# Reordering three stretches of a token-mixing and MLP kernel: late loads, the first low-rank products, and the entry to the last stage

**Profile.** How to read it: one execution, slowest core, us unless ns; L and a number is a source line. 1 busy time by engine, 2 the same in 40 slices (tenths; PEclk the granted TensorE clock), 3 DMA queues, 4 the chain that set the end, 5 groups by cost and what they waited for, 6 DMA issues and landing times.

```text
span 1107.0 us, 15385 instructions
## 1 busy us (share of the span) xinstructions
PE 1082.7 (98%) x5062; PEld 865.0 (78%) x5062; DVE 827.3 (75%) x1071; ACT 509.5 (46%) x819; POOL 307.6 (28%) x281
## 2 busy tenths in 40 slices
PE   8999999999999999999999999999999999999995
PEld 4578888877888888787888888888778888888883
DVE  4887868636444987699877777877987777777776
ACT  5656533355624312576666666666422222222234
POOL 1000006386201344013232323323322232222223
PEclk9999999999999999999999999999999999999998
DMA  9523331101013555216866575668745854764504
GB/s 367 216 101 109 114 115 39 39 20 39 20 38 133 228 192 208 76 76 242 306 226 262 218 279 227 245 251 289 294 165 221 341 198 178 307 273 179 230 1 152
DMA packets 58896, 199.74 MB, mean 180 GB/s; under 512 B 5600, under 2 KB 6880, under 8 KB 58336
## 3 DMA queue, kind: packets, MB, share of 16 engines
q1 hardware_dynamic: 58848, 199.11, 48.0%
HBM read 139.32 MB, written 59.77 MB: 180 GB/s over the span
## 4 chain that ended last, share of the span: by engine, by line
PE 49%; DVE 3%; issue 1%; ACT 1%; POOL 0%; DVEq 0%; ACTq 0%; POOLq 0%
PE ob L1343 13%; PE main L1385 13%; PE sm L1343 10%; PE sm L1385 8%; PE ob L1385 6%; DVE XR L2590 1%; DVE slot L2421 1%; DVE stage_last L2471 0%; POOL XR L913 0%; DVE stage L2471 0%; DVE XR L2657 0%; DVE t_tmp L2455 0%; DVE slot L2416 0%; DVE t_tmp L2464 0%; POOL raw L891 0%
## 5 line engine op out<-in xcount | busy, mean ns | idle before, releaser
L930 PE MATMUL main<-a_hi,w_hi 128*128 128x512 f32 x376 | 125.7, 415 | 0.0
L1343 PE MATMUL ob<-h_sum,slot 128*128 128x512 f32 x504 | 122.7, 392 | 0.0
L1797 ACT ACTIVATE slot<-raw 128x512 fp32r<-128x512 f32 x80 | 50.2, 631 | 157.1 <-PE main L1385 75.2
L930 PE MATMUL main<-a_lo,w_hi 128*128 128x512 f32 x376 | 116.7, 391 | 0.0
L930 PE MATMUL main<-a_hi,w_lo 128*128 128x512 f32 x376 | 116.2, 390 | 0.0
L1343 PEld LDWEIGHTS ob<-h_sum,slot 128*128 128x128 f32 x504 | 94.7, 188 | 21.5 <-DVE slot L2416 0.3
L2590 DVE SCALAR_TENSOR_TENSOR XR<-main,mods,XR 128x512 f32<-128x512 f32 x112 | 83.4, 749 | 32.1 <-PE main L1385 30.3
L930 PEld LDWEIGHTS main<-a_hi,w_lo 128*128 128x128 f32 x376 | 70.6, 188 | 15.6
L930 PEld LDWEIGHTS main<-a_lo,w_hi 128*128 128x128 f32 x376 | 70.6, 188 | 15.6
L930 PEld LDWEIGHTS main<-a_hi,w_hi 128*128 128x128 f32 x376 | 66.9, 188 | 17.8 <-issue 5.8
L1385 PE MATMUL main<-t_even,slot 128*128 128x512 f32 x336 | 79.3, 392 | 0.0
(11 more groups left out here) (354 smaller groups left out, 2485.1 us busy)
## 6 DMA issues: line engine op xcount, KB each, us to landing
hidden_kept<-stage SPq DMA_DIRECT2D x98, 512.0 KB, 4.0
raw<-wstream SPq DMA_DIRECT2D x60, 512.0 KB, 4.1
t_even<-hidden_kept SPq DMA_DIRECT2D x56, 512.0 KB, 6.0
raw<-wstream SPq DMA_DIRECT2D x16, 1024.0 KB, 6.1
stage<-hidden_kept SPq DMA_DIRECT2D x21, 512.0 KB, 5.5
stage_last<-hidden_kept SPq DMA_DIRECT2D x21, 512.0 KB, 6.2
wmod<-wm SPq DMA_DIRECT2D x4, 2048.0 KB, 23.4
mbuf<-wm SPq DMA_DIRECT2D x16, 512.0 KB, 4.0
```

Source lines behind the costliest of these rows:

```text
L930: ins = pe.matmul(main[:, bank, half * HALF:(half + 1) * HALF], w[:, slot, k, :], x[:, half * HALF:(half + 1) * HALF], start=begin, stop=end)
L1343: ins = pe.matmul(hid_bank(acc, odd), slots1[j][:, w, kp, :], parts[x][:, kp, :], start=PARTS[j][3] and kp == 0 and m == 0, stop=kp == KP ...
L1797: act.activation(slots2[j][:, 0, :, :, :], operand(s, j), ACT.Copy).then_inc(w2_hi, 1)
```

**Old kernel.**

| what | value |
|---|---|
| time, median of 3 runs (lowest to highest) | 1108.77 us (1108.65 to 1111.1) |
| the profiled execution's own time, and its span | 1108.77 us, 1107.0 us |
| busy: TensorE / VectorE / ScalarE / GpSimd | 98% / 75% / 46% / 28% |
| granted TensorE clock, mean | 0.994 |
| longest TensorE waits | 3.1 us at the start, 2.5 us for `hid` (L1844) in pair 2 |
| one read into the residual (L2590, 128x512) | 0.75 us |
| one low part (L2416 or L2471 alone, 128x512) | 0.68 us |

**Reference program.**

```python
mix = jnp.concatenate([y_gla, y_conv, y_pool], axis=-1) @ w_out      # 1024 x 1024 weights
x = x + g1 * mix                                                     # g1, sh2, sc2, g2 from adaln(c, w_mod, b_mod)
h2 = modulate(x, norm2_w, sh2, sc2)
return x + g2 * (jnp.square(jax.nn.relu(h2 @ w_mlp1)) @ w_mlp2)      # D_FF = 4096, 1024 tokens
```

**Change tried.** Three places are reordered; no instruction is added or taken away.

1. Sync engine: the late modulation loads and the tiles of the output projection change places. Before, tile T_OUT+4 was issued after late load 5; now it is issued after late load 9, and each of the following tiles comes behind the two late loads of its turn.
2. Pair 2: ScalarE's copy of the first product (`copy_out(2, 0, 0)`) is moved behind the operands of pair 0, and waits until VectorE has made all seven of their low parts (`t_lo` 7, before 1); four operands of pair 1 are made ahead of `first_out`, before two. VectorE makes the low part of the last sum (`sum_low(3)`) and other low parts ahead of the first `add_out`.
3. Entry to the last stage: VectorE makes more of the low parts (`w2_low`, `t_low`) ahead of the reads 1, 2, 3 and 4 of the first half chunk.

```diff
@@ sync @@
             load_tile(T_OUT + 3)
             sp.dma_start(X[:, 4:8, :], xt[4:8].rearrange("k p n -> p k n")).then_inc(x2_loaded[1], 16)
-            for i in range(4, 6):
-                load_late(i)
-            load_tile(T_OUT + 4)
-            for i in range(6, 10):
+            for i in range(4, 8):
                 load_late(i)
...
-            for t in range(T_OUT + 5, T_MLP + 2):
-                load_tile(t)
+            for t in range(T_OUT + 4, T_MLP + 2):
                 for i in range(2 * (t - T_OUT), min(2 * (t - T_OUT) + 2, NLATE)):
                     load_late(i)
+                load_tile(t)
@@ scalar, pair 2 @@
             plain_hidden(1, 1)
-
-            act.wait_ge(t_sum, 1)
-            act.wait_ge(t_lo, T_AT[0] + 1)
-            copy_out(2, 0, 0, ACC_A, 0, 0, 0)
             w1_high(2, 4, 0, True)
             t_high(0, 0, 5, "first")
             t_high(0, 0, 4, "first")
+            w1_high(2, 5, 0, True)
             t_high(0, 0, 6, "first")
-            w1_high(2, 5, 0, True)
-            for j in T_ORDER[:2]:
+            act.wait_ge(t_lo, NPART)
+            copy_out(2, 0, 0, ACC_A, 0, 0, 0)
+            for j in T_ORDER[:4]:
                 t_high(1, 1, j, "plain")
             first_out(2, 0)
-            act.wait_ge(t_lo, NPART)
             copy_out(2, 0, 1, ACC_A, 2, 0, 1)
-            t_high(1, 1, 1, "plain")
-            t_high(1, 1, 2, "plain")
             t_high(1, 1, 5, "plain")
@@ vector, pair 2 @@
             w1_low(2, 4, 0)
+            sum_low(3)
             t_low(0, 0, 5)
+            t_low(0, 0, 4)
+            w1_low(2, 5, 0)
+            t_low(0, 0, 6)
             add_out(2, 0, 0, ACC_B, 1, 0, 0)
-            t_low(0, 0, 4)
-            t_low(0, 0, 6)
-            sum_low(3)
-            w1_low(2, 5, 0)
@@ vector, entry to the last stage @@
             t_low(last_pair, 1, 5, "last")
-            read(0, 0, 1)
             t_made(last_pair, 1, 4)
             w2_low(0, 0, 4)
             t_low(last_pair, 1, 4, "last")
-            read(0, 0, 2)
+            read(0, 0, 1)
             w2_low(0, 0, 5)
             t_low(last_pair, 1, 6, "last")
             w2_low(0, 0, 6)
-            read(0, 0, 3)
             w2_low(1, 1, 0)
-            read(0, 0, 4)
-            w2_low(1, 1, 1)
-            w2_low(1, 1, 2)
-            for j in range(5, NPART):
+            for j in range(2, NPART):
                 read(0, 0, j)
-                w2_low(1, 1, 2 * j - 7)
-                w2_low(1, 1, 2 * j - 6)
+                w2_low(1, 1, j - 1)
+            w2_low(1, 1, NPART - 1)
```

**Estimate beforehand.** TensorE, busy for 98% of the span, was taken as the bound, so reordering costs only where it waits. Output projection 1.0 + pair 2 3.7 + last stage 1.5 = 6.2 us slower, 1115.0 us; range 1112.0 to 1118.0 us.

**Effect.** Run time went up by 0.58%.

The changed kernel takes 1115.88 us (median of 5 runs, 1115.26 to 1117.95) against 1110.06 us before (5 runs, 1108.65 to 1111.1): a ratio of 1.0058, 95% interval 1.0047 to 1.0069. The medians differ by 5.8 us; the ratio, which goes by 22 runs of the changed kernel, says about 6.4 us slower. The prediction was 1115.0 us.

What follows compares the result with a forecast made beforehand.

Steps and rivals of the forecast that it cites:

- The late tile of the output projection: Output projection: tile T_OUT+4, issued at about 393.1, is ready at about 406; TensorE wants it at 405.1; cost about 1 us.
- The first copy waits for all low parts of pair 0: Pair 2: low parts ready near 512.5 us, copy at 513.1, so product 2, before at 507.54, waits 5.6 us.
- The second copy near 519.3 us: Pair 2: product 4 waits for this copy, behind four operands of pair 1 and a ReLU and square, near 519.3.
- product 3 near 522.2 us: Pair 2: product 3 starts near 522.2 in place of 518.55, absorbing the old 2.50 us wait.
- its upper end: Top of the range, 1118.0 us: the long idle stretch in pair 2 might also cost some clock.
- Net of pair 2: Pair 2: net cost 3.7 us, with product 3 starting near 522.2 in place of 518.55.
- The old waits are absorbed: Pair 2's old 2.50 us wait is absorbed, and the last stage's 0.84 us wait at 803.79 goes away.
- Entry to the last stage: Last stage: reads 1 and 2 come about 2.5 us later, products 3 and 4 wait, TensorE falls 2.4 us behind; net 1.5 us.

**Why the prediction was right, and where its terms were off.**

The main cause of the measured outcome: in the third pair of hidden blocks (pair 2) two copies of ScalarE, which free a bank that later TensorE products add into, were put behind work that waits for other engines, the first copy behind weight parts that need a sum of GpSimd, the second behind two operands that need sums of VectorE. TensorE then stood idle for 6.6 us and ran most of its next product at half clock (4.78 us in place of 2.97). With pair 2 alone changed the kernel was 4.0 us slower (ratio 1.0041), and with pair 2 put back and the rest left changed 2.2 us slower (ratio 1.0022), against 1.0058 for the whole.

**The late tile of the output projection, forecast 1 us.** Right. A weight tile is issued behind four more loads, at 393.48 us, lands 7.0 us later, is split in 5.8 us, and TensorE waits 0.91 us for it. The kernel has fallen back by 1.15 us at the end of that stage. The later tiles did not make it wait, as forecast.

**The first copy waits for all low parts of pair 0, forecast a wait of 5.6 us.** The wait came and was 1 us longer, 6.62 us, but the chain to it was another. The forecast added up VectorE's work, ready near 512.5 us, and took the weight parts of product 3 as there when wanted. In fact ScalarE stood 5.03 us for GpSimd's sum that they are made of, which took 5.58 us in place of 1.61. With those parts moved behind the copy VectorE's low parts were ready at 510.8 us and the wait was 3.99 us. So VectorE's work was put too long and GpSimd's sum left out; that the two nearly offset is luck.

**The second copy near 519.3 us, product 3 near 522.2 us.** Both too early: less the 1.57 us that the kernel was late on entering the pair, the second copy ended at 520.9 us and product 3 started at 524.5 us. The second copy was late because the first was, and because two of VectorE's low parts in between took 2.30 us beside a sum of GpSimd, in place of 1.28. For product 3 the term that was left out of the sum is the clock. After the wait product 2 ran for most of its time at a granted clock of 0.50 (1.2 GHz) and took 4.78 us, not 2.97. The prediction had the clock only as its upper end. With 26 matmuls into an unused bank put into the wait the clock stayed at 1.00 (2.4 GHz) and product 2 took 3.06 us; the kernel's median was 1.1 us lower, which is within the intervals.

**Net of pair 2, forecast 3.7 us.** The two traces give 5.8 us, the timed runs 4.0 us by the medians and 4.6 us by the ratio. The traces' 5.8 us is over the timed cost because the old order of pair 2, which it is held against, is not always 19.4 us long. In a second trace with that order the third copy was waited for 3.7 us, not 2.50, the clock fell to 0.50 behind the wait, and the pair took 22.0 us. So the term was under the traces by what was left out (GpSimd's sum and the clock), and near the timed cost partly by luck: what it was to be held against was in some executions longer than the one trace showed.

**The old waits are absorbed.** Right, for the 2.50 us wait in pair 2 and for the 0.84 us wait in the last stage; both are gone from the trace after.

**Entry to the last stage, forecast 2.4 us behind and 1.5 us net.** Right: products 3 and 4 waited 0.95 and 1.70 us for the delayed reads, where there had been 0.47 us, product 4 started 2.4 us later, and the net was 1.27 us. One term was smaller: the first of the two delayed reads came 1.8 us later and not 2.5, the second 2.4 us.

**What the forecast did not see.** It told the pair as one chain: the first copy, then the second behind it. They are two. With pair 2 alone changed but the first copy put back at its early place, the kernel was no better (1115.34 us, ratio 1.0056): product 2 did not wait at all, and product 4 waited 6.48 us for the second copy, at which ScalarE arrives late because two more operands ahead of it need VectorE's sums. VectorE's new order alone cost nothing (ratio 0.9993). So over VectorE's new order ScalarE's late second copy is enough for the loss. Whether it is over VectorE's old order, and whether the late first copy would be enough with the second at its old place, was not tried.

The granted clock was 0.50 in the product behind the waits of 6.48 us (pair 2 alone changed) and 3.99 us (weight parts moved behind the copy), and 1.00 behind the 2.50 us wait of before. With pair 2 put back it was 1.00 through a wait of 3.68 us and fell to 0.50 a microsecond after TensorE had resumed. The Trainium skill ("TensorE: Matmul & The Clock Gate", section "What's actually happening") has the array at 1.2 GHz when idle and at 2.4 GHz when busy. The traces agree on the two levels; the last case shows that the fall can also come late, when TensorE is busy again.

**What to carry to other kernels.**

On an engine that works in order, an instruction that frees a buffer for the bottleneck engine should stand ahead of instructions that wait for a third engine; here, with the first copy back in its place and two operands that wait for VectorE ahead of the second, a copy of 0.58 us, the kernel was still 6.2 us slower (ratio 1.0056), no better than with both copies late (1.0041, the intervals overlap). Before one late release is blamed, look for the next one behind it: product 4 waited 6.48 us as soon as product 2 did not. And where a forecast has TensorE idle for several microseconds, put the matmuls after it at the lower clock into the sum (here 1.8 us for twelve of them), then ask how much of that is hidden under the next wait.

**What the runs showed of the hardware.**

GpSimd and VectorE hold each other up, and which one is slow can turn on a small gap. GpSimd's sum took 1.61 us where VectorE had a gap of 0.23 us beside it, and VectorE's operation then took 1.48 us in place of 0.68; rows of the kernel with VectorE's order alone changed:

```profile
507.48 1.61 POOL L870 TENSOR_TENSOR held<-raw 128x512 f32<-128x512 f32 x1 [5.31 <-DVE slot L2416]
...
508.17 1.48 DVE L2416 TENSOR_TENSOR slot<-raw,slot 128x512 fp32r<-128x512 f32 x1 [0.23 <-ACT slot L1785]
```

With pair 2 alone changed VectorE had no gap there, kept its 0.68 us, and the same sum took 5.59 us, until 1.1 us after VectorE had run out of work at 510.27 us:

```profile
505.80 5.59 POOL L870 TENSOR_TENSOR held<-raw 128x512 f32<-128x512 f32 x1 [5.30 <-DVE slot L2411]
```

All of these VectorE operations read two operands from SBUF. The Trainium skill ("GPSIMD Engine Reference", section "Key points") states that GpSimd shares its SBUF interfaces with VectorE, with contention for VectorE instructions with two SBUF inputs; the rows above agree. For this sum all eight traces go together: 1.61 or 1.62 us in the four in which ScalarE's first copy left VectorE a gap of 0.22 to 0.24 us, 5.58 to 6.20 us in the four without. That the gap is what let GpSimd through was not tried by adding one, and a gap is not always what decides: in two kernels with the old order of pair 2 a sum of GpSimd some 7 us later began beside two low parts of VectorE with no gap in either. In one trace the sum took 2.82 us and the low parts 1.28 us, in the other 1.60 us and 2.38 us.

The clock also fits a part of the spread between executions of one kernel. In every trace it falls to 0.50 (1.2 GHz) somewhere between 440 and 448 us, during or behind 32 matmuls of a single column, and costs there 1.7 us of full-speed work (the stretches' length times what is missing to a granted clock of 1.00); in the trace with VectorE's order alone changed it cost 3.4 us at this place. The trace with 26 matmuls added has another such fall near 32 to 40 us, also 1.7 us, which no other trace has. The kernel before ran in 1106.87 to 1113.05 us, and many of its executions lie together near 1107, 1108.7 and 1110.2 us, with mean granted clocks of about 0.996, 0.994 and 0.993, so some 1.7 us apart. Only one of these executions has a trace, so that each step is one such fall is not shown; but a difference of one or two microseconds between two single traces should be looked up in them before it is put down to a change.
